# Result stores of the expert blocks issued by GpSimd, and another wait ahead of the down-weight loads

## The chip, the cores and the metric

One core of a Trainium2 chip runs the whole program. The metric is the device time of one execution in microseconds (us). A core has a matrix engine (TensorE, PE in the profile), VectorE (DVE), ScalarE (ACT), GpSimd (POOL) and a sync engine (SP), each with its own instruction stream, tied together by semaphores, and 16 DMA engines that move data between HBM and the on-chip memory. SP, ScalarE and GpSimd can issue DMAs; each has its own DMA queue, and all three queues are served by the same 16 engines.

## The reference

A transformer block on 1024 tokens of width 1024, in float32: an adaptive layer norm, a mixer (a gated linear recurrence and a windowed attention), a residual with a second norm, and a mixture of 32 experts. Only the experts matter here:

```
gate = silu(x_block @ w1[e]); up = x_block @ w3[e]      # 1024 -> 512
y_block = (gate * up) @ w2[e]                            # 512 -> 1024
out = layer_norm(ALPHA * x + gt2 * sum over the token's 2 experts of weight * y)
```

Each token goes to two experts, so 2048 rows are spread over 32 experts. w1, w3 and w2 of one expert are 2 MB each.

## The kernel before

The program first computes the conditioning vectors, the projections, the mixer, the second norm and the routing (up to about 739 us in the profile). The routing makes blocks of 32 rows (BLK) that belong to one expert; there are 78 of them here. The rows of the result have a scratch tensor in HBM, y_d, to which each block's result is stored and from which the closing stage gathers two rows per token.

**Experts.** TensorE walks through the 32 experts in an order that the plan fixes, eight turns of four buffer sets (b = 0 to 3). For each block it computes gate (`gate_done`), up (`up_done`), waits for `hidT_ready`, and computes the down product (`y_done`). Gate and up share line 1620, the down product is line 1631.

**SP loads the weights.** The first four experts are loaded ahead. For each later expert `load_expert` waits until the up weights of the expert in front have landed and until `up_done` says that the old tenant of the set is through, and issues the gate and up loads (`load_gate_up`, line 365). Then it waits until this expert's own gate weights have landed and for `y_done`, and issues the down load (`load_down`, line 368). After the last expert SP loads two norm rows and x2 (4 MB) for the closing stage.

**GpSimd gathers the inputs.** The block's 32 rows are laid out as 128 partitions by 256 columns (four quarters of a row below each other, Q4 = 4). Three input buffers `xg` and three result buffers `yo` are used in turn (TURN = 3). When VectorE has transposed block n's rows (`xT_ready`), GpSimd copies the indices of block n + 3 (line 480) and issues its gather (line 464).

**ScalarE** computes Silu of the gate (line 736), then waits until VectorE has scaled the block's result (`y_scaled`), and issues the store of `yo[s]` to y_d (line 738), 128 KB per block.

**VectorE**, per block: the product of gate and up and its transposes (lines 1197, 1199), the transpose of the next block's rows (1202), and the scaling of the down product into `yo[s]` (1205). Ahead of the last it waits for `y_out[s]`, the landing of the store of three blocks before. After the last block it waits for all stores and raises `blocks_out` (line 1211).

**The store's pattern** writes from 128 partitions to HBM rows cut into quarters:

```python
act.dma_start(y_d[bass.ds(j * (TURN * BLK) + s * BLK, BLK), :].rearrange("r (q c) -> q r c", q=Q4),
              yo[s]).then_inc(y_out[s], 16)
```

**Clears.** Much earlier GpSimd clears the part of y_d that no block may fill, in eight DMAs (line 449, `y_cleared`), and ScalarE waits for them before the mixer's main loop.

**Closing stage.** GpSimd gathers two rows per token for eight tiles of tokens (line 489), TensorE adds them by weight (1648, 1649), VectorE and ScalarE norm them, and SP stores the result.

Of the kernel before, what the change touches and what calls it, by code (L numbers as in the profile page):

```python
# [17 lines left out]
P = 128  # L18
# [3 lines left out]
NT = T // P  # L22
# [14 lines left out]
BLK = 32  # L37
Q4 = P // BLK
# [6 lines left out]
TURN = 3  # L45
# [9 lines left out]
def block_kernel(nc, x, c, w_in, b_in_row, b_in_cols, w_out, hg_lower_cols, hg_norm, attn_sinks, rel_bias,  # L55
# [5 lines left out]
    with ctx:  # L61
# [3 lines left out]
        def sem(name):  # L65
            return ctx.enter_context(nc.semaphore(name))
# [15 lines left out]
        def slot(s):  # L82
            return ring[:, s * SLOT:(s + 1) * SLOT]
# [12 lines left out]
        def part(n):  # L96
            cut[0] += n
            assert cut[0] <= 17792, cut[0]
            return area[:, cut[0] - n:cut[0]]
# [17 lines left out]
        xin = [part(D) for _ in range(2)] + [ring[:, 4 * SLOT + t * D:4 * SLOT + (t + 1) * D] for t in range(NT - 2)]  # L117
# [40 lines left out]
        xg, yo = [part(QW) for _ in range(2)], [part(QW) for _ in range(2)]  # L158
# [67 lines left out]
        def bank(b, n=1):  # L226
            return ps[:, b * 512:(b + n) * 512]
# [5 lines left out]
        y_d = nc.dram_tensor("y_d", [MAX_BLOCKS * BLK, D], f32).ap()  # L233
# [33 lines left out]
        w1_in, w3_in, w2_in = ([sem(f"{n}_in{b}") for b in range(SETS)] for n in ("w1", "w3", "w2"))  # L267
# [3 lines left out]
        gate_done, up_done, silu_out, hid_ready, hidT_ready, y_done, y_scaled = (sem(n) for n in (  # L271
            "gate_done", "up_done", "silu_out", "hid_ready", "hidT_ready", "y_done", "y_scaled"))
        y_out = [sem(f"y_out{s}") for s in range(TURN)]
        blocks_out, y_cleared, ys_in = sem("blocks_out"), sem("y_cleared"), [sem(f"ys_in{t}") for t in range(NT)]
# [21 lines left out]
        def arrived(eng, name):  # L296
            s, n = place[name]
            eng.wait_ge(piece_in[s], 16 * n)
# [16 lines left out]
        def _(sp):  # L315
# [47 lines left out]
            def load_gate_up(b, e):  # L363
                for W, src, arrived_in in ((W1[b], w1, w1_in[b]), (W3[b], w3, w3_in[b])):
                    sp.dma_start(pieces(W), src[e].rearrange("o q p w -> (o p) q w")).then_inc(arrived_in, 16)  # L365

            def load_down(b, e):
                sp.dma_start(pieces(W2[b]), w2[e].rearrange("o q p w -> (o p) q w")).then_inc(w2_in[b], 16)
# [23 lines left out]
            def load_expert(b, p, turn):  # L392
                e = sp.value_load(orderi[0:1, bass.ds(p, 1)], min_val=0, max_val=NE - 1)
                last = sp.value_load(bendi[0:1, bass.ds(p - SETS, 1)], min_val=1, max_val=MAX_BLOCKS)
                sp.wait_ge(w3_in[b - 1], turn * 16 + (16 if b else 0))
                sp.wait_ge(up_done, last)
                load_gate_up(b, bass.ds(e, 1))
                sp.wait_ge(w1_in[b], turn * 16 + 16)
                sp.wait_ge(y_done, last)
                load_down(b, bass.ds(e, 1))  # L400

            with sp.Fori(1, NE // SETS) as i:
                for b in range(SETS):
                    load_expert(b, i * SETS + b, i)
# [19 lines left out]
        @block.gpsimd  # L424
        def _(pool):
            nc.gpsimd.memset(ones[:], 1.0).then_inc(set_up, 1)
            nc.gpsimd.memset(keep[:], 1.0).then_inc(filled, 1)
            nc.gpsimd.memset(slot_tok[:, MAX_BLOCKS:], 0).then_inc(set_up, 1)
            nc.gpsimd.memset(eps, EPS)
            nc.gpsimd.memset(mean[:], 1.0 / P).then_inc(set_up, 1)  # L430
            pool.wait_ge(filled, 1)
            nc.gpsimd.memset(keep[:].rearrange("p (c s) -> p c s", s=CHUNK)[:, :, 0:1], 0.0).then_inc(set_up, 1)
            pool.wait_ge(set_up, 4)

            pool.wait_ge(trep_read, AH)
            pool.dma_start(diffs_d, trep).then_inc(diffs_out, 16)
            pool.wait_ge(diffs_out, 16)
            skewed = bass.AP(tensor=diffs_d.tensor, offset=P - 1, ap=[[AH * DIFFS - 1, P], [DIFFS, AH], [1, BAND]])
            pool.dma_start(bias, skewed).then_inc(bias_in, 16)

            for r in range(4):
                pool.wait_ge(row_ready, r + 1)
                pool.dma_start(gates_d[r // 2:r // 2 + 1, (r % 2) * 512:(r % 2 + 1) * 512], rowbuf[0:1, :]).then_inc(row_out, 16)

            pool.wait_ge(xn_ready, NT)
            nc.gpsimd.memset(xin[0], 0.0).then_inc(filled, 1)
            pool.wait_ge(filled, 2)
            for n in range(NT):
                pool.dma_start(y_d[(NT + NT + n) * P:(NT + NT + n + 1) * P, :], xin[0]).then_inc(y_cleared, 16)

            pool.wait_ge(rows_in, 16 * 7)
            arrived(pool, "wo0")
            for i, s in enumerate((0, 3)):
                if i:
                    pool.wait_ge(piece_in[3], 16 * 8)
                for m in range(4):
                    w = slot(s)[:, m * D:(m + 1) * D]
                    nc.gpsimd.tensor_tensor(w, w, gt1, ALU.mult).then_inc(wo_scaled, 1)  # L458

            for b in range(2):  # L460
                pool.wait_ge(n2_out[b], 16 * NT // 2)

            def gather(s):
                nc.gpsimd.indirect_dma_start(
                    out=xg[s], out_offset=None, in_=n2_d,
                    in_offset=bass.IndirectOffsetOnAxis(ap=pick[:, s:s + 1], axis=0)).then_inc(xg_in[s], 16)

            pool.wait_ge(plan_ready, 1)
            turns = pool.value_load(turned[0:1, 3:4], min_val=1, max_val=MAX_BLOCKS // TURN)
            picks = pool.alloc_register("picks")  # L470
            pool.reg_mov(picks, 2)
            pool.wait_ge(table_ready, 1)
            nc.gpsimd.tensor_copy(pick[:], slot_tok[:, 0:TURN]).then_inc(pick_ready, 1)
            pool.wait_ge(pick_ready, 1)
            for s in range(TURN):
                gather(s)
            with pool.Fori(0, turns) as j:
                for s in range(TURN):
                    pool.wait_ge(xT_ready, j * TURN + s + 1)
                    nc.gpsimd.tensor_copy(pick[:, s:s + 1], slot_tok[:, bass.ds(j * TURN + s + TURN, 1)]).then_inc(pick_ready, 1)  # L480
                    pool.wait_ge(pick_ready, picks)
                    pool.reg_add(picks, picks, 1)
                    gather(s)


            pool.wait_ge(blocks_out, 1)
            for t in range(NT):
                for ch, buf in enumerate((ya, yb)):
                    nc.gpsimd.indirect_dma_start(
                        out=buf[t], out_offset=None, in_=y_d,  # L490
                        in_offset=bass.IndirectOffsetOnAxis(ap=sloti[:, ch, t:t + 1], axis=0)).then_inc(ys_in[t], 16)
            pool.wait_ge(tail_rows, 16 * 2)
            for t in range(NT - 1):
                pool.wait_ge(gained, t + 1)
                nc.gpsimd.tensor_tensor(ya[t], ya[t], b2, ALU.add).then_inc(fin_ready, 1)
# [3 lines left out]
        def _(act):  # L499
# [136 lines left out]

            act.dma_start(gt1, gates_d[0:1, :].broadcast_to([P, D])).then_inc(rows_in, 16)
            act.dma_start(g1, ln1_g.broadcast_to([P, D])).then_inc(norm_in, 16)
            act.wait_ge(y_cleared, 16 * NT)
            for period in range(UNITS + 1):  # L640
                u = period - 1
                for part3 in range(3):
                    n = 3 * period + part3
# [89 lines left out]
            with act.Fori(0, turns) as j:  # L733
                for s in range(TURN):
                    act.wait_ge(gate_done, j * TURN + s + 1)
                    nc.scalar.activation(sl, bank(2)[:, 0:P], ACT.Silu).then_inc(silu_out, 1)  # L736
                    act.wait_ge(y_scaled, j * TURN + s + 2)
                    act.dma_start(y_d[bass.ds(j * (TURN * BLK) + s * BLK, BLK), :].rearrange("r (q c) -> q r c", q=Q4),
                                  yo[s]).then_inc(y_out[s], 16)

            act.wait_ge(blocks_out, 1)
            nc.scalar.preload_act_table_set("natural_log_exp_and_others")
# [10 lines left out]
        def _(dve):  # L753
# [235 lines left out]
            for period in range(UNITS + 1):  # L989
                u = period - 1  # L990
                h = u // 2
                for part3 in range(3):
                    n = 3 * period + part3
# [96 lines left out]
            for t in range(NT):  # L1090
# [8 lines left out]
                r = rbuf[t % 2]  # L1099
# [84 lines left out]
            dve.wait_ge(plan_ready, 1)  # L1184
            turns = dve.value_load(turned[0:1, 3:4], min_val=1, max_val=MAX_BLOCKS // TURN)
            dve.sem_inc(y_scaled, 1)
            for s in range(TURN):
                dve.sem_inc(y_out[s], 16)
            dve.wait_ge(xg_in[0], 16)
            V.transpose(xT, xg[0]).then_inc(xT_ready, 1)  # L1190
            with dve.Fori(0, turns) as j:
# [523 lines left out]
```

## Time and profile before

| | us |
|---|---|
| median of 3 runs | 1402.44 (1400.69 to 1402.57) |
| the profiled execution | 1398.71 |
| its span, first to last instruction | 1396.6 |
| TensorE busy in the span | 1152.5 (83%) |
| VectorE busy | 626.9 (45%) |
| ScalarE busy | 230.8 (17%) |
| GpSimd busy | 155.8 (11%) |
| share of DMA on the chain that ended last | 37% |
| moved to and from HBM | 308.58 MB, 221 GB/s over the span |

Busy times of the engines do not add up to the span; what sets the end is read from the chain that ended last, which is followed back from the last instruction. The DMA share of a window is the mean busy share of the 16 DMA engines; as the packets' times overlap a little, it can be slightly over 1. In the DMA queues, q1 is SP's, q10 is ScalarE's and q0 is GpSimd's.

### The profile page before, as it was taken

To read this page: it belongs to the slowest core of one execution; us is meant where nothing else is said; L and a number is where in the kernel's file an instruction comes from. 1 tells how busy PE (TensorE), PEld (TensorE's weight loads), DVE (VectorE), ACT (ScalarE), POOL (GpSimd) and SP (SyncE) were. 2 spreads that over 40 slices of the span, in tenths; PEclk is the share of its full clock that TensorE was granted. 3 is DMA by queue.
4 is the path that set the end of the run, shared out by engine and by line. 5 is a ranking of instruction groups with operands and counts; after the bars stand their busy time and mean duration, and the time that the engine had idled before them with its cause. 6 is when DMAs were issued, how large, how long until landed. Compare 5 with 4: busy or idle time off the path is not lost.

```text
span 1396.6 us, 35665 instructions
## 1 busy us (share of the span) xinstructions
PE 1152.5 (83%) x15274; PEld 767.6 (55%) x15275; DVE 626.9 (45%) x1540; ACT 230.8 (17%) x463; POOL 155.8 (11%) x216
## 2 busy tenths in 40 slices
PE   5899999899999997999937888888766887687553
PEld 3435455445555554545536777777645775575421
DVE  4656577626666666379672222222211222121137
ACT  1200032324444442112210000000000000000012
POOL 0000100020000002000002111111100111011044
PEclk9998999999999999999958999999977999798767
DMA  9956510210000024043299899899999999989973
GB/s 324 338 182 241 199 42 1 97 54 0 1 1 0 1 61 151 0 125 136 90 398 353 317 354 364 336 357 345 340 340 376 348 352 337 376 350 357 363 300 129
DMA packets 101367, 308.58 MB, mean 221 GB/s; under 512 B 9050, under 2 KB 20474, under 8 KB 101196
## 3 DMA queue, kind: packets, MB, share of 16 engines
q1 hardware_dynamic: 74224, 255.86, 48.5%
q10 hardware_dynamic: 19292, 26.83, 5.5%
q0 software_dynamic: 7808, 25.31, 4.9%
q8 instruction: 27, 0.44, 0.1%
q14 instruction: 16, 0.13, 0.0%
HBM read 279.66 MB, written 28.33 MB: 221 GB/s over the span
## 4 chain that ended last, share of the span: by engine, by line
PE 43%; DMA 37%; DVE 12%; ACT 3%; issue 3%; SPq 1%; ACTq 1%; POOL 0%; DVEq 0%; POOLq 0%
DMA ring<-in_w 17%; PE ps L1330 14%; DMA area<-in_w 10%; DMA hx<-in_w 8%; PE ps L1562 6%; PE ps L1620 3%; PE ps L1463 3%; PE ps L1411 3%; PE ps L1491 2%; PE ps L1631 2%; PE ps L1296 2%; PE ps L1445 1%; SPq L365 1%; DVE small L903 1%; DMA y_d<-small 1%
## 5 line engine op out<-in xcount | busy, mean ns | idle before, releaser
L1330 PE MATMUL ps<-hx,ring 128*128 128x512 f32 x544 | 262.1, 621 | 5.0 <-DVE hx L859 4.2
L1620 PE MATMUL ps<-ring,keep 128*32 128x128 f32 x5248 | 164.7, 285 | 25.3 <-DMA ring<-in_w 17.0
L1620 PEld LDWEIGHTS ps<-ring,keep 128*32 128x32 f32 x5248 | 155.0, 115 | 37.5 <-DMA ring<-in_w 20.2
L1330 PEld LDWEIGHTS ps<-hx,ring 128*128 128x128 f32 x544 | 100.9, 197 | 108.5 <-issue 107.6
L1197 DVE TENSOR_TENSOR ones<-mean,ps 128x64 f32<-128x64 f32 x156 | 31.4, 201 | 276.2 <-PE ps L1620 269.1
L1631 PE MATMUL ps<-ring,area 128*32 128x256 f32 x1312 | 86.8, 408 | 51.0 <-DVE area L1199 33.3
L1631 PE MATMUL ps<-area 128*32 128x256 f32 x1184 | 78.2, 405 | 47.3 <-DVE area L1199 28.8
L736 ACT ACTIVATE mean<-ps 128x128 f32<-128x128 f32 x78 | 21.7, 278 | 574.2 <-PE ps L1620 514.7
L1631 PEld LDWEIGHTS ps<-ring,area 128*32 128x32 f32 x1312 | 48.3, 115 | 79.7 <-issue 66.7
L1562 PE MATMUL ps<-ring 128*128 128x512 f32 x192 | 86.0, 605 | 1.4 <-DVE area L1100 1.4
L1631 PEld LDWEIGHTS ps<-area 128*32 128x32 f32 x1184 | 43.8, 115 | 72.6 <-issue 60.9
L1620 PE MATMUL ps<-hx,keep 128*32 128x128 f32 x2560 | 78.3, 281 | 5.3 <-DMA hx<-in_w 5.3
L1411 PEld LDWEIGHTS ps<-area 128*128 128x128 f32 x448 | 57.2, 191 | 41.9 <-DVE area L929 23.0
L1620 PEld LDWEIGHTS ps<-hx,keep 128*32 128x32 f32 x2560 | 74.7, 114 | 9.8 <-DMA hx<-in_w 6.6
L1205 DVE TENSOR_TENSOR area<-ps,area 128x256 f32<-128x256 f32 x52 | 22.1, 425 | 117.5 <-PE ps L1631 89.2
L1620 PE MATMUL ps<-area,keep 128*32 128x128 f32 x2176 | 66.4, 280 | 5.4 <-DMA area<-in_w 5.4
L1620 PEld LDWEIGHTS ps<-area,keep 128*32 128x32 f32 x2176 | 62.9, 113 | 9.5 <-DMA area<-in_w 6.7
L1411 PE MATMUL ps<-area 128*128 128x64 f32 (+1 forms) x448 | 58.2, 272 | 9.8 <-DVE area L929 9.2
L1463 PE MATMUL ps<-ring,hx 128*128 128x512 f32 x128 | 61.2, 613 | 4.5 <-DVE area L963 4.5
L1562 PEld LDWEIGHTS ps<-ring 128*128 128x128 f32 x192 | 36.7, 195 | 45.5 <-issue 43.3
L480 POOL COPY pick<-slot_tok 128x1 int32 x78 | 14.4, 184 | 416.8 <-DVE keep L1202 413.6
L458 POOL TENSOR_TENSOR ring<-ring,area 128x1024 f32<-128x1024 f32 x8 | 19.1, 2414 | 352.2 <-DMA ring<-in_w_out 232.3
(268 smaller groups left out, 1437.8 us busy)
## 6 DMA issues: line engine op xcount, KB each, us to landing
ring<-in_w SPq DMA_DIRECT2D x48, 2048.0 KB, 13.6
area<-in_w SPq DMA_DIRECT2D x32, 2048.0 KB, 16.9
hx<-in_w SPq DMA_DIRECT2D x16, 2048.0 KB, 18.9
ring<-in_ada_w SPq DMA_DIRECT2D x12, 2048.0 KB, 9.7
ring<-in_w_in SPq DMA_DIRECT2D x5, 2048.0 KB, 11.9
y_d<-area ACTq DMA_DIRECT2D x52, 128.0 KB
y_d<-area POOLq DMA_DIRECT2D x8, 512.0 KB, 13.1
area<-in_x ACTq DMA_DIRECT2D x8, 512.0 KB, 3.8
```

The costliest lines, as they stand in the source:

```text
L458: nc.gpsimd.tensor_tensor(w, w, gt1, ALU.mult).then_inc(wo_scaled, 1)
L736: nc.scalar.activation(sl, bank(2)[:, 0:P], ACT.Silu).then_inc(silu_out, 1)
L1197: V.tensor_tensor(hid[:, f], sl[:, f], bank(3)[:, f], ALU.mult).then_inc(hid_ready, 1)
L1205: V.tensor_tensor(yo[s], bank(6)[:, 0:QW], gt2, ALU.mult).then_inc(y_scaled, 1)
L1296: last = M(bank(2 + n % 2), lhsT=cond_wide[:, k, :], rhs=view(f"ada{n}")[:, k, :], start=(k == 0), stop=(k == KD - 1))
L1330: last = M(bank(z % 2), lhsT=stationary[:, k], rhs=hT[:, k, half * HALF:(half + 1) * HALF], start=(k == 0), stop=(k == KD - 1))
L1411: last = M(bank(4 + s % 2)[:, i * n:(i + 1) * n], lhsT=a[:, i * P:(i + 1) * P], rhs=rhs, start=True, stop=True)
L1463: M(bank(0), lhsT=hT[:, k, i * P:(i + 1) * P], rhs=view("hi")[:, k, :], start=(k == 0), stop=(k == KD - 1))
L1491: step = M(bank(half), lhsT=mixT[:, m, t * P:(t + 1) * P], rhs=wo[m // 4][:, m % 4, half * HALF:(half + 1) * HALF], start=(m == EARLY_M[0] ...
L1562: last = M(bank(2 * (t % 2) + half), lhsT=mixT[:, m, t * P:(t + 1) * P], rhs=wo[m // 4][:, m % 4, half * HALF:(half + 1) * HALF], start=(m ...
L1620: last = M(o[g * BLK:(g + 1) * BLK, 0:P], lhsT=xT[:, k * BLK:(k + 1) * BLK], rhs=W[:, k, g * P:(g + 1) * P], start=(k == 0), stop=(k == KD ...
L1631: last = M(bank(6)[q * BLK:(q + 1) * BLK, 0:QW], lhsT=hidT[:, k * BLK:(k + 1) * BLK], rhs=w2v[:, k, q * QW:(q + 1) * QW], start=(k == 0), ...
```

## The change

The stores of the blocks' results move from ScalarE's loop to GpSimd's, behind the gather of the same turn. The wait ahead of the down load names the landing of the down weights of the expert in front in place of the own gate weights. VectorE no longer gives the three `y_out` semaphores their first 16; the last three of the eight clears do, and those who waited for all clears wait for both.

```diff
@@ load_expert (SP)
                 load_gate_up(b, bass.ds(e, 1))
-                sp.wait_ge(w1_in[b], turn * 16 + 16)
+                sp.wait_ge(w2_in[b - 1], turn * 16 + (16 if b else 0))
                 sp.wait_ge(y_done, last)
                 load_down(b, bass.ds(e, 1))
@@ clears (GpSimd)
             for n in range(NT):
-                pool.dma_start(y_d[(NT + NT + n) * P:(NT + NT + n + 1) * P, :], xin[0]).then_inc(y_cleared, 16)
+                cleared = y_cleared if n < NT - TURN else y_out[n - NT + TURN]
+                pool.dma_start(y_d[(NT + NT + n) * P:(NT + NT + n + 1) * P, :], xin[0]).then_inc(cleared, 16)
@@ ahead of the blocks (GpSimd)
+            pool.wait_ge(y_cleared, 16 * (NT - TURN))
+            for s in range(TURN):
+                pool.wait_ge(y_out[s], 16)
             pool.wait_ge(plan_ready, 1)
@@ the blocks (GpSimd)
                     gather(s)
+                    pool.wait_ge(y_scaled, j * TURN + s + 2)
+                    pool.dma_start(y_d[bass.ds(j * (TURN * BLK) + s * BLK, BLK), :].rearrange("r (q c) -> q r c", q=Q4),
+                                   yo[s]).then_inc(y_out[s], 16)
@@ ahead of the mixer's loop (ScalarE)
-            act.wait_ge(y_cleared, 16 * NT)
+            act.wait_ge(y_cleared, 16 * (NT - TURN))
+            for s in range(TURN):
+                act.wait_ge(y_out[s], 16)
@@ the blocks (ScalarE)
                     nc.scalar.activation(sl, bank(2)[:, 0:P], ACT.Silu).then_inc(silu_out, 1)
-                    act.wait_ge(y_scaled, j * TURN + s + 2)
-                    act.dma_start(y_d[bass.ds(j * (TURN * BLK) + s * BLK, BLK), :].rearrange("r (q c) -> q r c", q=Q4),
-                                  yo[s]).then_inc(y_out[s], 16)
@@ ahead of the blocks (VectorE)
             dve.sem_inc(y_scaled, 1)
-            for s in range(TURN):
-                dve.sem_inc(y_out[s], 16)
```

## Rows read from the trace of the kernel before

**Rows 1.** The chain that ended last: start us, us, engine or DMA, tile, line.

```profile
749.05 3.53 PE ps L1620 x128
...
755.35 3.53 PE ps L1620 x128
...
823.91 17.11 DMA area<-in_w
...
1322.74 3.68 PE ps L1631 x32
1327.03 10.20 DMA y_d<-small
```

**Rows 2.** A window: length, busy us of each engine (instructions), TensorE clock, DMA share, GB/s.

```profile
823.44:1311.32 487.88, 378.40 (x10272) 315.40 (x10272) 101.85 (x390) 17.78 (x64) 75.50 (x130) 0.92 0.93 353
```

**Rows 3.** DMA queues and one issue, 820 to 1325 us: packets, MB, share; KB, us to landing.

```profile
q1 hardware_dynamic: 40529, 160.80, 83.2%
q10 hardware_dynamic: 8820, 8.76, 4.9%
q0 software_dynamic: 3168, 8.65, 4.8%
...
area<-n_d,pick POOLq DMA_INDIRECT x44, 5.7
```

**Rows 4.** Short windows: length, TensorE clock, DMA share, GB/s.

```profile
945.00:955.00 10.00, 1.00 1.02 400
955.50:957.50 2.00, 1.00 0.40 156
...
975.50:978.00 2.50, 1.00 0.30 117
```

**Rows 5.** SP's DMA issues in order of time, 935 to 985 us.

```profile
956.24 0.37 SPq L368 DMA_DIRECT2D ring<-in_w  x1
...
977.30 0.37 SPq L368 DMA_DIRECT2D area<-in_w  x1
```

**Rows 6.** DMA queues of 902.83 to 922.83 us, then of 1063.07 to 1080.33 us.

```profile
q1 hardware_dynamic: 1584, 6.29, 80.6%
...
q10 hardware_dynamic: 395, 0.39, 5.5%
...
q1 hardware_dynamic: 1586, 6.30, 96.8%
...
q10 hardware_dynamic: 109, 0.11, 1.8%
```

**Rows 7.** DMA of 1327 to 1338 us: GB/s in 40 slices, the store's queue.

```profile
GB/s 447 387 387 447 462 402 417 402 447 402 432 372 447 432 398 309 127 82 101 123 78 134 93 82 130 93 89 123 86 119 67 63 45 34 19 34 0 0 0 0
...
q10 hardware_dynamic: 132, 0.13, 3.4%
```

**Rows 8.** Instructions that write y_d: ns min/median/max, first and last start.

```profile
L738 ACTq DMA_DIRECT2D y_d<-area x52: 554/554/1195, 749.7 to 1309.2; - x52
...
L449 POOL DMA_DIRECT2D y_d<-area x8: 531/533/582, 159.5 to 163.2; - x8
```

**Rows 9.** GpSimd in order of time, 751 to 756 us, idle time before in brackets.

```profile
754.05 0.18 POOL L480 COPY pick<-slot_tok 128x1 int32 x1 [4.38 <-DVE keep L1202]
755.00 0.98 POOL L464 DMA_INDIRECT small<-n_d,pick  x1 [0.77 <-POOL pick L480]
```

**Rows 10.** GpSimd's DMA queue and issues, 80 to 240 us.

```profile
q0 software_dynamic: 1280, 4.20, 6.5%
...
y_d<-area POOLq DMA_DIRECT2D x8, 512.0 KB, 13.1
gates_d<-area POOLq DMA_DIRECT2D x4, 2.0 KB, 5.3
```

**Rows 11.** VectorE's waits, 823 to 1340 us: us in total, times, longest.

```profile
DVE area L1205 <- DMA y_d<-area: 28.3, 8, 4.5
DVE small L1205 <- DMA y_d<-small: 14.4, 4, 4.3
```

## The prediction

> **What bounds the kernel now.** I read the chain that ended last first. From 743 to 823 us it is TensorE's: block after block of 6.30 us, while the first experts' weights are already there. From 823.91 us on each link is a DMA of weights from HBM, one expert every 17 to 21 us; the last expert's down weights are waited for until 1322.74 us. Then comes a 10.2 us wait for the last result store, and after it the closing stage of about 59 us [rows 1]. So the stage to look at is 823.44 to 1322.74 us, 499.3 us, in which the eighth to the thirty-second expert (25) are loaded and 66 blocks gathered (3168 packets of 48 each) [rows 3]. TensorE, VectorE, ScalarE and GpSimd have slack there; a faster one is worth nothing unless it changes what the DMA engines do.
>
> The DMA engines look full (share 0.93 [rows 2]), but are not quite. When all are fed the window shows 1.02 and 400 GB/s. Once per expert the share falls to 0.40 for 2 us or to 0.30 for 2.5 us [rows 4]: 5 to 6 of 16 engines at work. The dips sit where the sync engine is about to issue (956.24, 977.30 [rows 5]), while it waits for a transfer that most engines have finished and a few have not. So a minority of engines is late, and a landing waits for the latest.
>
> Why a minority? Count packets. The weights' queue (q1) has about 3970 bytes per packet, and an expert's three transfers are 1584 packets: 3 x (512 of 4 KB + 16). A gather has 48: 32 of 4 KB + 16. I take the 16 for completions, one per engine. ScalarE's store queue (q10) has 993 bytes per packet, and the single store of 1327 to 1338 us has 132: 128 of 1 KB + 4 [rows 3, 6, 7]. Four completions: I read that each store runs on four engines only. Its pattern on the HBM side begins with a dimension of four (Q4). These four carry their sixteenth of the weights and a quarter of every store. The last window agrees: after weights and x2 have passed at 370 to 460 GB/s, the rate falls to about 100 GB/s, a quarter of the engines, for 6 us more [rows 7].
>
> Time per packet, from the shares of 820 to 1325 us: weights 0.832 x 505 us x 16 / 40529 = 166 ns, store 45 ns, gather 122 ns [rows 3]; all below is divided by the full share, 1.02. An expert's weights are 99 packets per engine: 16.1 us. A gather is 3 per engine: 0.36 us. A store is 33 on four engines: 1.44 us there, 0.36 us averaged over 16. Check: on a loaded engine an expert costs 16.1 + 3 x 1.80 = 21.5 us with three blocks in its time, 17.9 with one; two windows with the same 1584 and 1586 weight packets took 20.00 us (395 store packets, three stores) and 17.26 us (109, about one) [rows 6]. The model is 4 to 7% long and its slope too steep (1.80 against 1.37 us per block), the pattern right.
>
> **The change part by part.** *Stores on GpSimd.* ScalarE loses 78 issues of 0.55 us and a wait for VectorE's result; its next Silu waits for TensorE anyway. GpSimd gains 78 issues. Its own direct DMA issue is 0.53 us, its gather 0.98 us with 0.77 us before it, its index copy 0.18 us [rows 8, 9]: together 2.5 us of a 6.3 us block. Queued behind its new wait for `y_scaled` is the next gather. That is issued some 2.5 us later than now, lands 5.7 us after [rows 3], and is used three blocks (18.9 us) on: cover about 10 us. Cost nothing; without the cover 2.5 us a block.
>
> The gain is in the engines. The rows show no GpSimd DMA of this shape. The nearest: in 80 to 240 us its queue (q0) moves eight 512 KB clears and four 2 KB rows in 1280 packets = 8 x (128 + 16) + 4 x (16 + 16), sixteen completions each [rows 10], and a gather of the same 1 KB runs goes out as 4 KB packets on all sixteen [rows 3]. So I take it that the stores no longer load always the same four. Bounds: spread evenly, a store costs 0.36 us per engine as small packets, 0.3 us as large ones; on four fixed engines 1.44 us as now, or 9 packets x 166 ns = 1.5 us if packed.
>
> Even: 25 x 16.1 + 66 x (0.36 + 0.36) = 450 us. By share: 0.93 x 499.3 / 1.02 = 455 us. I take 453, 46 us less than 499.3. Perfect balance will not be reached: the window with one store took 17.26 us, 0.4 us over its even cost of 16.8. For 0.2 us lost per expert I take off 5: **41 us**. Does TensorE become the bound? 66 blocks x 6.30 = 416 us, under 458; an expert of eight blocks takes 50 us, three experts' loads into the other buffers 3 x 16.1 + 8 x 0.72 = 54 us. No, but it is near. Before 823 us nothing is gained: those loads are released by TensorE.
>
> The Trainium skill, "DMA: Bandwidth & Descriptors", section "Why a DMA increments its semaphore by 16 and not by 1", has the number of engines set by the outermost dimension of both patterns; ScalarE's queue takes the lowest-numbered ones, GpSimd's a run of neighbours that moves on from DMA to DMA, with all 16 signing. By that rule the trace's counts of 4 and 16 completions agree, and a store costs 0.36 us on average as in the sum.
>
> *VectorE's waits for a store.* Twelve waits, 42.7 us in all, longest 4.5 us [rows 11]: the buffer comes round after three blocks, so these stores take 19 us and more, lined up in their own queue. They go. By themselves they are worth nothing, as the chain is DMA there; if only the weights came faster they would be late next.
>
> *The last store.* 10.2 us from issue to landing, its end in the 6 us lag of the four engines [rows 1, 7]. It will still start under x2's 4 MB: 4.4 us of queue (a gather's 5.7 less its own transfer) and about 3 us for its packets taken in turn with x2's, 7.5 us. **3 us** gained; bounds 0 and 6. The gathers of the closing stage follow it; x2 has landed by then in both.
>
> *Down weights after the down weights in front.* The sync engine waits for an earlier landing than that of the own gate weights, so it issues one transfer earlier, never later. The order of transfers stays, the wait for `y_done` guards the buffer as before, and behind it stand only the next expert's gate and up. For the late engines this is worth nothing now, as they always have work. With even engines the old rule leaves one transfer (5.4 us) of cover, the new two. The thin place stays at gate and up, issued on the landing of the up weights under one down transfer. I put the edit at 0 to 3 us and take 0.
>
> *Clears on `y_out`, increments removed.* The clears are issued by 164 us [rows 8] and land hundreds of us before the blocks; the waits for them are long satisfied: 0.
>
> Sum: 41 + 3 = 44 us. The profiled execution took 1398.7 us (span 1396.6), so 1354.7; the median of the runs is 3.7 us above it, which gives **1358 us**.
>
> **The rivals.** *Same four engines (0.09).* If GpSimd's queue also puts each store on four fixed engines, it costs 1.44 us there as before and only the last store's order changes: 1399 to 1404 us. For it: the pattern with the four in front is unchanged. Against it: every GpSimd DMA seen has sixteen completions. The Trainium skill, same page, section "Issuing engines are not separate DMA queues", says that DMAs from any engine run on the same 16 and that spreading them saves issue time only; by that rule the time would be this rival's.
>
> *Half the gain (0.10).* The engines are late for another reason as well, or the thin place leaves dips once no store holds an engine back; a third to three quarters of 41 is kept: 1370 to 1390 us. For it: the model is 4 to 7% long.
>
> *Slower (0.07).* Four fixed engines, and the store in packets of 4 KB: 1.5 us against the 1.37 measured per block less the gather's 0.36, so 0.1 to 0.5 us more per store. 66 x that is 7 to 33 us: 1409 to 1435. It decides as soon as a store holds its four engines longer than the present one.
>
> *The forecast (0.74)*: 1346 to 1368 us. Upper end: 10 us more of imbalance. Lower end: the 46 in full, 6 for the last store, 4 more if the share route is long.
>
> **How the numbers follow.** The range takes the forecast's own and the half gain, 1346 to 1390. A measurement of this kernel tells 0.2% (2.8 us) from no change. Faster 0.74 + 0.10 = 0.84, same 0.09, slower 0.07.
>
> **What would show it.** No packets of ScalarE's queue in the blocks; GpSimd's with 48 to 150 more per block. An expert with three blocks near 18.5 us in place of 20.0, with one near 17. The dips to 0.3 gone, the stage's share near 1.0. No wait of VectorE for `y_d` in the blocks; the last down weights waited for until about 1282 us; the last store under 8 us. I am wrong if the dips stay as deep (same four engines), if they stay only at the gate and up issues (cover, not engines), or if VectorE waits for gathers.

## The result and the profile after

The changed kernel takes 1332.2 us, the median of three runs (1323.74 to 1333.6), against 1402.44: a ratio of 0.9487, 95% interval 0.9458 to 0.9516. Run again later beside the kernel before it gave 0.9508 (0.947 to 0.9545). Forecast were 1358 us and a range of 1346 to 1390. The sign and the four late engines came out, the size did not: 70 us were gained where 44 were forecast, and the time lies below the range. The profiled execution took 1332.2 us, with a span of 1330.5.

Read first as before: the chain that ended last.

```profile
867.03 3.74 PE ps L1624 x128
917.83 18.39 DMA ring<-in_w
936.24 17.79 DMA ring<-in_w
...
1249.31 16.27 DMA area<-in_w
1265.70 2.58 PE ps L1635 x32
1269.40 6.97 DMA y_d<-small
```

L1624 and L1635 are the lines L1620 and L1631 of before. TensorE stays on the chain until 917.83 us instead of 823.91 [rows 1]; then come weights, now one expert every 17.4 us ((1249.31 - 917.83) / 19), where it was every 20.0 us ((1322.74 - 823.91) / 25). The last down weights are waited for until 1265.70 us in place of 1322.74.

The same stage in two windows (length, busy us of TensorE, its weight loads, VectorE, ScalarE and GpSimd, TensorE's clock, DMA share, GB/s):

```profile
826.24:1265.70 439.46, 363.27 (x10401) 308.83 (x10401) 102.89 (x395) 18.02 (x65) 127.82 (x196) 0.98 1.03 400
743.00:826.24 83.24, 71.80 (x2048) 62.38 (x2044) 18.93 (x73) 3.60 (x13) 24.47 (x38) 0.97 0.89 334
```

The first window is the stage that took 499.3 us. Its share is 1.03 and its rate 400 GB/s, which before only the stretches between dips had [rows 4]. The dips are gone. The GB/s in 40 slices show it, first before (820 to 1325 us, slices of 12.6 us), then after (820 to 1270 us, slices of 11.3 us):

```profile
GB/s 356 363 349 371 328 365 334 349 376 316 353 375 321 378 298 340 370 320 371 399 366 350 353 323 360 331 359 364 310 367 376 387 350 381 293 359 355 362 363 375
```

```profile
GB/s 347 398 400 402 401 401 402 403 362 392 400 403 402 401 402 401 403 401 400 406 404 402 400 402 403 403 401 400 402 404 405 402 403 401 401 400 404 401 404 406
```

The one low slice left (362) is another matter: until 915.1 us the sync engine waited for TensorE to free a buffer, 14.3 us long.

The DMA queues and two of the issues of 820 to 1270 us (packets, MB, share; KB each, us to landing), which answer to [rows 3]:

```profile
DMA packets 53723, 179.74 MB, mean 399 GB/s; under 512 B 9869, under 2 KB 9869, under 8 KB 53723
q1 hardware_dynamic: 40859, 162.07, 91.4%
q0 software_dynamic: 12864, 17.68, 11.2%
...
y_d<-area POOLq DMA_DIRECT2D x44, 128.0 KB, 7.3
...
y_d<-small POOLq DMA_DIRECT2D x23, 128.0 KB, 7.2
```

ScalarE's queue is gone. Of q0's packets 67 x 48 = 3216 are gathers; the other 9648 over 67 stores are 144 each. These are not the 128 pieces of 1 KB with 16 completions that the count suggests: the first line has no packet between 512 B and 2 KB. By the trace's packet records of the whole execution, the 78 stores have 9984 packets of 1 KB less than before (78 x 128), and 2496 of 4 KB (78 x 32), 7488 of 16 bytes (78 x 96) and 936 of 4 bytes (78 x 12) more. So a store now is 32 packets of 4 KB with all the data, 96 of 16 bytes, whose purpose no run shows, and 16 completions of 4 bytes. Before it was 132: 128 of 1 KB and 4 completions. So all sixteen engines now sign for a store, as they did for GpSimd's clears [rows 10]. That agrees with the Trainium skill, "DMA: Bandwidth & Descriptors", section "Why a DMA increments its semaphore by 16 and not by 1": GpSimd's DMAs get a completion from all sixteen, ScalarE's only from those that carry data. The count says who signs; which engines carry the data only the experiments can say.

What GpSimd pays (ns min/median/max, first and last start), beside [rows 8]:

```profile
L489 POOL DMA_DIRECT2D y_d<-area x52: 762/762/772, 753.1 to 1253.9; - x52
...
DMA to landing us min/median/max: 4.2/7.2/15.8
```

VectorE's twelve waits for stores within the blocks, 42.7 us before [rows 11], are gone. What is left is the wait for the last store, 7.9 us where it was 10.6.

The sync engine's issues of two experts' loads (two transfers each at L365, gate and up; one at L368, down), beside [rows 5]:

```profile
947.62 0.93 SPq L365 DMA_DIRECT2D hx<-in_w  x2
954.04 0.37 SPq L368 DMA_DIRECT2D area<-in_w  x1
965.56 0.95 SPq L365 DMA_DIRECT2D area<-in_w  x2
971.03 0.37 SPq L368 DMA_DIRECT2D area<-in_w  x1
```

The down load follows gate and up after 6.4 and 5.5 us. Before it followed after 13.4 us, at 956.24 [rows 5], where gate and up had gone out at:

```profile
942.87 0.93 SPq L365 DMA_DIRECT2D ring<-in_w  x2
```

So the second edit also does what its text says. Whether it is worth anything is the first question to the runs.

**Where the 66.1 us of the span went.** Up to the first gather's issue the kernels do the same work, and it came at 736.08 us instead of 733.07: 3.0 lost. From there to the start of the DMA-bound stage it is 90.2 us against 90.4. The stage: 439.5 against 499.3, 59.8 gained. From the start of the last down product to VectorE's go-ahead after the last store 10.9 us against 14.7: 3.8 gained, the store's landing 6.97 us after issue against 10.20. The rest of the closing stage 53.9 against 59.1: 5.2 gained. Sum -3.0 + 0.2 + 59.8 + 3.8 + 5.2 = 66.0.

The 5.2 us do not lie in the work. VectorE's last instruction starts 47.7 us after that go-ahead before and 47.4 us after it in the changed kernel. What differs is what follows it. VectorE's last instruction before (start us, us):

```profile
1385.14 3.25 DVE L1250 TENSOR_TENSOR ring<-ring 128x1024 f32<-128x1024 f32 x1
```

And after:

```profile
1323.97 3.24 DVE L1254 TENSOR_TENSOR ring<-ring 128x1024 f32<-128x1024 f32 x1
```

From its end to the end of the span it is 1396.6 - 1388.4 = 8.2 us before, and 1330.5 - 1327.2 = 3.3 us after. In both, the last bytes of `out` have passed some 2.5 us after VectorE's end. What differs is a stretch behind them, in which no engine and no DMA is busy (length, busy times, clock, DMA share, GB/s; before, then after):

```profile
1390.89:1396.60 5.71, 0.00 (x0) 0.00 (x0) 0.00 (x0) 0.00 (x0) 0.00 (x0) 0.50 0.00 0
```

```profile
1329.71:1330.50 0.79, 0.00 (x0) 0.00 (x0) 0.00 (x0) 0.00 (x0) 0.00 (x0) 0.50 0.00 0
```

### The profile page after: what moved, and what is told of

It is laid out like the page before. It is cut to its first block, busy times and chain, and to the rows that moved or that the text cites. A ratio compares the mean times of both kernels' runs of the same rounds, so it can differ in the third digit from the quotient of the medians.

```text
span 1330.5 us, 35639 instructions
## 1 busy us (share of the span) xinstructions
PE 1133.8 (85%) x15274; PEld 757.9 (57%) x15275; DVE 627.0 (47%) x1540; ACT 230.8 (17%) x463; POOL 218.4 (16%) x294
## 4 chain that ended last, share of the span: by engine, by line
PE 52%; DMA 29%; DVE 12%; ACT 3%; issue 3%; ACTq 1%; POOL 0%; DVEq 0%; POOLq 0%; SPq 0%
PE ps L1334 14%; DMA ring<-in_w 13%; DMA area<-in_w 13%; PE ps L1624 7%; PE ps L1566 6%; PE ps L1635 4%; PE ps L1467 4%; PE ps L1415 3%; PE ps L1495 2%; PE ps L1300 2%; PE ps L1449 1%; DVE small L909 1%; PE ps L1554 1%; DMA ring<-in_ada_w 1%; DVE ring L1242 1%
## 5 line engine op out<-in xcount | busy, mean ns | idle before, releaser
L1624 PE MATMUL ps<-ring,keep 128*32 128x128 f32 x5248 | 156.5, 277 | 11.3 <-DVE keep L1194 7.7
L1624 PEld LDWEIGHTS ps<-ring,keep 128*32 128x32 f32 x5248 | 149.5, 112 | 20.0 <-issue 13.7
L1635 PE MATMUL ps<-ring,area 128*32 128x256 f32 x1312 | 81.0, 387 | 37.8 <-DVE area L1203 35.1
L1635 PE MATMUL ps<-area 128*32 128x256 f32 x1184 | 75.4, 394 | 38.6 <-DVE area L1203 29.7
L1635 PEld LDWEIGHTS ps<-ring,area 128*32 128x32 f32 x1312 | 46.6, 111 | 63.2 <-issue 49.0
L1635 PEld LDWEIGHTS ps<-area 128*32 128x32 f32 x1184 | 43.1, 111 | 61.8 <-issue 49.4
L1624 PE MATMUL ps<-hx,keep 128*32 128x128 f32 x2560 | 75.1, 274 | 2.1 <-DMA hx<-in_w 2.1
L1624 PEld LDWEIGHTS ps<-hx,keep 128*32 128x32 f32 x2560 | 72.1, 111 | 5.4 <-DMA hx<-in_w 2.4
L489 POOL DMA_DIRECT2D y_d<-area x52 | 39.7, 763 | 209.5 <-DVE area L1209 204.8
L1624 PE MATMUL ps<-area,keep 128*32 128x128 f32 x2176 | 64.7, 277 | 5.5 <-DMA area<-in_w 5.5
L1624 PEld LDWEIGHTS ps<-area,keep 128*32 128x32 f32 x2176 | 61.4, 112 | 9.4 <-DMA area<-in_w 6.7
## 6 DMA issues: line engine op xcount, KB each, us to landing
ring<-in_w SPq DMA_DIRECT2D x48, 2048.0 KB, 11.7
```

What stands on the lines that cost most here:

```text
L489: pool.dma_start(y_d[bass.ds(j * (TURN * BLK) + s * BLK, BLK), :].rearrange("r (q c) -> q r c", q=Q4), yo[s]).then_inc(y_out[s], 16)
L1624: last = M(o[g * BLK:(g + 1) * BLK, 0:P], lhsT=xT[:, k * BLK:(k + 1) * BLK], rhs=W[:, k, g * P:(g + 1) * P], start=(k == 0), stop=(k == KD ...
L1635: last = M(bank(6)[q * BLK:(q + 1) * BLK, 0:QW], lhsT=hidT[:, k * BLK:(k + 1) * BLK], rhs=w2v[:, k, q * QW:(q + 1) * QW], start=(k == 0), ...
```

## The experiments

Times are medians; ratios are to the kernel before on the same chip, with 95% intervals. "The stage" is here, for comparison of any two kernels, from the first gather's issue to the last block's store in the profile: 594.0 us before, 533.3 after.

### Which of the two edits

**Only the stores moved.** Against the changed kernel:

```diff
-                sp.wait_ge(w2_in[b - 1], turn * 16 + (16 if b else 0))
+                sp.wait_ge(w1_in[b], turn * 16 + 16)
```

> The changed kernel with the old wait ahead of the down loads (own gate weights), so only the stores are moved. Engines theory (a store no longer holds back the same four DMA engines, and that is the whole gain): 1330 to 1338 us, the changed kernel's time, expert period 17.5 us, DMA share 1.02. Rival (the part of the gain beyond my forecast comes from the earlier down loads): 1345 to 1362 us, with short dips of the DMA share at the down loads.

1333.52 us, 0.950 (0.9456 to 0.9544), stage 532.1. The whole gain is there without the second edit.

**Only the wait changed**, the same line the other way, in the kernel before.

> The kernel before with only the new wait ahead of the down loads. Engines theory: the late engines always have work, so 1398 to 1403 us, expert period 20 us with three blocks, the dips still there but shorter or moved, since the others run ahead further. Rival (the weights' queue runs dry because the down load is issued late): most of the gain, 1335 to 1365 us.

1392.27 us, 0.9936 (0.9915 to 0.9957), stage 585.9. So the edit by itself gains 9 us where I had put 0 (at most 3), and the expected 1398 to 1403 us were missed. The issues, one short window, and the weights' queue of 820 to 1250 us:

```profile
961.65 0.93 SPq L365 DMA_DIRECT2D hx<-in_w  x2
968.13 0.37 SPq L368 DMA_DIRECT2D area<-in_w  x1
```

```profile
920.00:921.00 1.00, 1.00 (x44) 1.00 (x40) 0.42 (x1) 0.00 (x0) 0.89 (x1) 1.00 0.26 102
```

```profile
q1 hardware_dynamic: 34974, 138.90, 81.8%
```

The down load goes out 6.5 us after gate and up, but the dips remain, a quarter of the engines at 102 GB/s: an earlier issue does not balance the engines. The gain comes in small steps: gate and up of the eighth expert are issued 0.9 us earlier than before (822.58 against 823.44 us), those of the last 8.5 us (1289.97 against 1298.46), about 0.3 us per expert. The two gains do not add: with the stores moved the edit is worth nothing (1332.2 against 1333.5). What the trace adds is the time that a weight packet holds its engine: 0.818 x 430 us x 16 / 34974 = 161 ns, where it was 166. Over the 99 packets per engine of 25 experts that is about 12 us, an estimate that covers the 8 us by which the stage is shorter. With the stores moved a packet takes 161 ns with either wait, which agrees with the edit being worth nothing there. Why the packets get shorter was not settled.

### Queue or engines

The change moves the stores to another queue and, by the packet counts, off four fixed engines. These runs leave the queue alone and change the number of engines.

**One store over the whole block on ScalarE.** The HBM side of the pattern no longer begins with a dimension of four. Each 1 KB piece goes to another place within its block, so the experts' part of the output is mixed up; bytes and pieces are those of before.

```diff
-                    act.dma_start(y_d[bass.ds(j * (TURN * BLK) + s * BLK, BLK), :].rearrange("r (q c) -> q r c", q=Q4),
+                    act.dma_start(y_d[bass.ds(j * (TURN * BLK) + s * BLK, BLK), :].rearrange("r (q c) -> (r q) c", q=Q4),
```

> The kernel before, stores still issued by ScalarE, old wait; only the HBM side of the store is written as 128 runs of 1 KB one behind the other in place of four by 32 runs, so the quarters of a row land in other places of y_d than the closing gathers look for (the result of the experts is mixed up; bytes and run lengths are the same). Engines theory: 144 packets per store in place of 132 (128 + 16 completions), spread over all engines, 1328 to 1342 us. Rival (it is the queue that matters, ScalarE's against GpSimd's): 1398 to 1404 us with the store waits of VectorE still there.

1323.75 us, 0.9454 (0.9426 to 0.9483), stage 525.1. Its DMA of 820 to 1250 us:

```profile
GB/s 350 414 412 408 408 410 410 408 292 416 408 408 411 409 408 412 408 408 410 408 410 408 408 410 410 408 408 411 409 407 411 409 409 408 411 408 408 410 410 409
...
q1 hardware_dynamic: 39491, 156.84, 90.7%
q10 hardware_dynamic: 9504, 8.65, 5.9%
```

9504 packets over 66 stores are 144, 128 and sixteen completions, on ScalarE's own queue. The whole gain is there without GpSimd and without the second edit; the time is below the 1328 to 1342 us expected.

**Four stores of 32 rows each on ScalarE**, with every piece where it was:

```diff
-                    act.dma_start(y_d[bass.ds(j * (TURN * BLK) + s * BLK, BLK), :].rearrange("r (q c) -> q r c", q=Q4),
-                                  yo[s]).then_inc(y_out[s], 16)
+                    for q in range(Q4):
+                        act.dma_start(y_d[bass.ds(j * (TURN * BLK) + s * BLK, BLK), q * QW:(q + 1) * QW],
+                                      yo[s][q * BLK:(q + 1) * BLK, :]).then_inc(y_out[s], 16)
```

> The kernel before, stores issued by ScalarE, old wait; each store is cut into four DMAs of 32 rows by 1 KB (one quarter of the columns each), and the three store semaphores count 64 per block. Engines theory: outermost dimension 32 on both sides, so each runs on all 16 engines: 4 x (32 + 16) = 192 packets per block, 12 per engine in place of 33 on four; 3 more small packets per engine and block than the changed kernel, 66 x 3 x 0.045 = 9 us at the most: 1332 to 1345 us. Rival (queue): 1398 us or more, as ScalarE's queue then has more DMAs.

1328.23 us, 0.9484 (0.9469 to 0.950), stage 525.9; 192 packets per block, 4 x (32 + 16). This too is below the expected times (1332 to 1345 us), and here the result is right.

**The same with the second edit.**

> The four small stores per block on ScalarE, with the new wait ahead of the down loads as well. Engines even: the wait is worth nothing then, as in the run with the stores alone: 1322 to 1330 us, the best of the kernels with the right result. Rival (the wait adds its 9 us here too): 1315 to 1320 us.

1330.77 us, 0.950 (0.9463 to 0.9537), stage 527.0, just above the span of times expected. With even engines the edit adds nothing, here as with the stores on GpSimd.

**Eight engines, and two**, on ScalarE, the pieces again in another order within the block and the output mixed up:

```diff
-                    act.dma_start(y_d[bass.ds(j * (TURN * BLK) + s * BLK, BLK), :].rearrange("r (q c) -> q r c", q=Q4),
+                    act.dma_start(y_d[bass.ds(j * (TURN * BLK) + s * BLK, BLK), :].rearrange("r (q c) -> (r q) c", q=Q4).rearrange("(n k) c -> k n c", k=8),
```

and k=2 for two.

> The kernel before (ScalarE's stores, old wait), the HBM side of the store a pattern whose outermost dimension is 8, over 1 KB runs (rows land elsewhere in y_d, so the experts' result is mixed up; bytes and run length are the same). Engines theory: eight engines, 128 + 8 = 136 packets per store, 17 per loaded engine: 0.75 us in place of 1.46 per block. With an expert's weights at 15.5 us (as measured in the changed kernel) the loaded engines need 25 x 15.5 + 66 x (0.36 + 0.75) = 461 us, against 508 with four: 47 us less than before, 1350 to 1362 us. Rival (anything but the old pattern is good, or the bytes set the time): as with sixteen, 1320 to 1332 us.

Eight: 1355.66 us, 0.9669 (0.964 to 0.9698), stage 549.5. Its last store, alone in its queue from 1287 to 1297 us, is 128 packets and 8 completions:

```profile
q10 hardware_dynamic: 136, 0.13, 3.7%
```

> As the run with eight, but the outermost dimension is 2. Engines theory: two engines, 128 + 2 = 130 packets per store, 65 per loaded engine, 2.87 us per block: 25 x 15.5 + 66 x (0.36 + 2.87) = 601 us, 93 us more than with four: 1480 to 1510 us, more if the stores' own queue becomes the bound (65 packets in turn with 65 of the weights are 13 us per store, over the 7.6 us per block). Rival (bytes, or the queue): 1400 us.

Two: 1529.05 us, 1.0909 (1.0873 to 1.0945), stage 720.5. Its rate from 820 to 1250 us and its store queue in that time, in which 47 stores were issued; then the shares of the chain that ended last, and the issue of a store (ns min/median/max):

```profile
GB/s 231 65 410 406 373 370 289 390 277 360 232 57 48 41 332 406 375 373 317 109 259 399 379 239 330 344 363 231 276 360 392 275 363 235 59 52 184 411 406 340
...
q10 hardware_dynamic: 6037, 6.09, 4.1%
```

```profile
PE 57%; ACTq 16%; DVE 13%; DMA 6%; issue 4%; ACT 3%; DVEq 0%; POOL 0%; POOLq 0%
...
L738 ACTq DMA_DIRECT2D y_d<-area x52: 528/1246/8953, 753.0 to 1450.4; - x52
```

A store is 128 packets of 1 KB again, with 2 completions by the packet records. With two engines late the rate falls to about 50 GB/s, an eighth of 400; with four it fell to about 100, a quarter. But late weight loads are not what sets this kernel's time. DMA is 6% of its chain, where it was 37%. What stands there is the issue of the store by ScalarE (ACTq, L738), which takes up to 9.0 us in place of 0.55 and so holds back the next Silu, and with it TensorE. That the crowded store queue of two engines holds up the issue is likely, but not shown. It is a second path, which the expectation of 1480 to 1510 us named without giving it a time.

The argument therefore rests on four, eight and sixteen engines: the same bytes on the same queue, stage 594.0, 549.5 and 525.1 us. For eight I had expected 47 us less than with four, worked out from the packets on the loaded engines, and 44.5 came. With the queue alone changed (1333.5 us) and the number of engines alone changed (1323.8 and 1328.2 us) giving the same gain, a fixed group of loaded engines is shown as the cause.

### Does GpSimd's queue move on from engine to engine?

**The two-engine pattern on GpSimd**: k=2 in the changed kernel (pieces in another order, output mixed up, as above).

> The changed kernel (GpSimd's stores), with the same pattern of outermost dimension 2. If GpSimd's queue moves on from engine to engine, or spreads any store over sixteen: 1325 to 1345 us and 144 packets per store, as in the changed kernel. If it uses fixed engines for a given pattern: as ScalarE's with two, about 100 us over the kernel before or more.

1349.94 us, 0.9646 (0.9615 to 0.9678). Stage 550.7. Its rate, packets, and the queues of the weights and of GpSimd, 820 to 1250 us:

```profile
GB/s 381 381 381 390 384 382 390 385 381 387 388 382 384 393 381 382 390 388 379 393 395 406 383 382 389 386 380 389 388 381 382 392 397 393 389 388 381 383 393 381
...
DMA packets 57874, 166.21 MB, mean 387 GB/s; under 512 B 17354, under 2 KB 17354, under 8 KB 57874
...
q1 hardware_dynamic: 37583, 149.28, 90.7%
q0 software_dynamic: 20291, 16.93, 12.7%
```

The pattern that made the kernel 130 us slower on ScalarE costs about 20 us over the changed kernel here (0.9646 against 0.9487 and 0.9508), and there is not one dip. So the data is not on two fixed engines. Two things were not as expected: the time (1325 to 1345 us) and the packets, 272 per store in place of 144, which are the same 32 of 4 KB with the data, 224 of 16 bytes and 16 completions.

The rate is lower but even. From the two profiles I estimate where it went. A weight packet takes 166 ns in place of 161, which is 12 us over 25 experts. The packets of GpSimd's queue take 0.11 us more per block and engine (0.127 x 430 / 63.4 against 0.112 x 450 / 67), which is 7 us over 66 blocks. The stage is 17 us longer. Why the weight packets take longer is not shown.

The rule, from the same section of the Trainium skill, that GpSimd's DMAs go to a run of neighbouring engines that moves on with each DMA, fits these rows. So would a store spread over all sixteen every time. The landing does get later as the leading dimension falls (5.5, 7.2 and 9.6 us with the whole block, four and two), as it would with fewer engines per store, but the 16-byte packets grow with it.

**Whole-block pattern, on GpSimd** (`"r (q c) -> (r q) c"` in the changed kernel, output mixed up), and beside it **the changed kernel again.**

> The changed kernel, its stores on GpSimd with the HBM side as 128 runs one behind the other (rows land elsewhere in y_d, the experts' result is mixed up). Moving-run theory: GpSimd's stores of four engines are even only on average, which costs the 5 to 8 us between the changed kernel and the even stores on ScalarE; with all sixteen in every store they go: 1322 to 1328 us. Rival (GpSimd's queue itself costs them, by its descriptors or its 144 packets): as the changed kernel beside it, 1330 to 1334 us.

> The changed kernel once more, beside the others on the same chip: 1330 to 1334 us by either theory.

1325.49 us, 0.9463 (0.9423 to 0.9503), and the changed kernel 1331.04 us, 0.9508 (0.947 to 0.9545): the intervals overlap. The stages in the profiles are 527.3 and 533.5 us. The store queue of the first, 820 to 1250 us:

```profile
q0 software_dynamic: 6381, 17.43, 10.8%
```

It has 48 packets per store, 32 of 4 KB and 16, where the changed kernel has 96 of 16 bytes more; a store lands after 5.5 us, not 7.2. The stages differ by 6 us, but the run cannot say whether the small packets cost them or a store on fewer engines at a time, and the times alone do not separate the two kernels at all. Between the two theories of the expectation it decides nothing.

### How much is there to gain

**No block stores at all**, and no waits for them (`y_d` is cleared in full at the start instead, and the experts' result is missing from the output):

```diff
-                    pool.wait_ge(y_scaled, j * TURN + s + 2)
-                    pool.dma_start(y_d[bass.ds(j * (TURN * BLK) + s * BLK, BLK), :].rearrange("r (q c) -> q r c", q=Q4),
-                                   yo[s]).then_inc(y_out[s], 16)
```

> The changed kernel without the blocks' stores (the experts' result is left out of the output; the closing gathers read zeros, for which the whole of y_d is cleared early, in 16 more clears). Bytes theory (the stage moves its bytes at 402 GB/s): the stage has 8.65 MB less, 21 us less; TensorE's 66 blocks x 6.30 = 416 us are then about equal to the DMA's 413, so 12 to 20 us less than the changed kernel plus the last store's 7 us: 1305 to 1315 us. Rival (the stores cost only what they hold engines back, and that is gone): 1322 to 1330 us, the last store's wait alone.

1311.36 us, 0.9346 (0.9309 to 0.9383). TensorE is on the chain until 1081 us; then the weights' links are 16.1 us:

```profile
1081.26 15.69 DMA area<-in_w
1096.96 16.47 DMA area<-in_w
1113.45 16.10 DMA ring<-in_w
```

From the first gather's issue to the last down product the profile has 508.2 us (735.73 to 1243.97), where the changed kernel's has 529.6 (736.08 to 1265.70): 21.4 us less. 66 stores x 131 KB at 402 GB/s are 21.5 us, so in this stage the stores now cost about their bytes. The whole kernels stand 21 us apart as well, but that is in part chance: the wait for the last store is gone too (8 us), and the closing stage is 10 us longer. Before, the stores cost 91 us in all. (Without stores TensorE sets the end of more blocks, so the agreement is no exact test.)

## Why the prediction was right in kind and too small

**Four late engines: right.** The count of completions, the dips, the lag of the last store, all read from the trace of before, were confirmed by changing the number of engines alone (eight and sixteen) and by changing the queue alone (the stores moved, and the two-engine pattern on GpSimd). Two engines on ScalarE deepened the dips, but another path set that kernel's time. The stage's share went from 0.93 to 1.03, the dips went, VectorE's waits went.

**The step that failed is the size of the stage:** "Time per packet ... 166 ns" and with it "16.1 us" per expert, then 453 and "I take off 5". The stage was forecast at 458 us and took 439.5. The terms as measured:
- A weight packet takes 161 ns, not 166: 0.914 x 450 us x 16 / 40859 = 161.1. An expert's 99 are 99 x 0.1611 / 1.02 = 15.63 us; over 25 experts that is 11.7 us less than forecast.
- The 5 us for imperfect balance were not lost: the share is 1.03 throughout.
- Of my two routes I took a value 3 us above the packet route's 450. With the right packet that route gives 25 x 15.63 + 66 x 0.72 = 438.3 us, 1.2 short.

11.7 + 5 + 3 - 1.2 = 18.5, the whole miss of the stage. The term for stores and gathers was right in size: 0.112 x 450 / 67 / 1.02 = 0.74 us per block against 0.72, though a store goes out as 32 packets of 4 KB and 112 small ones and not as either shape I had bounded. The price of 166 ns was carried over from the kernel before as if it were fixed, and it is not. It does not follow from the evenness of the engines either: with the new wait alone the engines are uneven and a weight packet takes 161 ns; with the two-engine pattern on GpSimd they are even and it takes 166; with sixteen engines on ScalarE it takes 158. What sets it stays open. My own check had shown the model 4 to 7% long against two windows; I noted it and corrected nothing. A simpler sum was open: the stage moves 25 x 6.29 + 66 x 0.262 = 174.5 MB [rows 3, 6], and the rate when all are fed stood in the trace, 400 GB/s [rows 4]. That gives 436 us, 3 off the measured time.

**TensorE as the next bound: right.** It stays on the chain until 917.8 us instead of 823.9, because weights still lie ready from before; but the DMA engines run at about 400 GB/s from 826 us on, with the one slice of 362 ahead of 917.8, so the stage's length is theirs. An expert takes 17.4 us in the mean where I expected 18.5 with three blocks and 17 with one.

**Last store: nearly.** 10.20 to 6.97 us where I had 7.5; the stretch gained 3.8, not 3.

**The wait's edit: right in this kernel, wrong alone.** Nothing beside moved stores (1333.5 against 1332.2), nothing beside four stores (1330.8 against 1328.2), but 9 us on the kernel before. I had put it at 0 to 3, and for the late engines at nothing "as they always have work"; what that left out is that the packets themselves get shorter, 161 ns for 166.

**GpSimd's load: right, prices off.** Its store takes 0.76 us to issue, not 0.53: the row I used [rows 8] is one of a store of whole rows. It waits for VectorE up to 12.8 us, but no block waits for a late gather. Clears: 0, as said.

**The closing stage: not forecast.** 5.2 us were gained after VectorE's last instruction. From its end to the span's end it is 8.2 or 8.3 us in every kernel with the block stores on ScalarE, whatever their pattern, and in the one without block stores 8.5. With them on GpSimd it is 3.3 us in four kernels and 5.0 in the fifth, the whole-block pattern. The last stores of `out` are issued, and their bytes pass, at the same distance in all; why the end behind them comes sooner stays open.

**The sum.** Forecast 1358, measured 1332.2, 25.8 us apart: stage 19.0 (60.0 against 41, with the 0.2 ahead of it), last store 0.8, end 5.2, a later start -3.0, and 3.7 because the profiled execution of before lay that much under its median and that of after did not. Sum 25.7.

**The range.** It ran from 1346 because it allowed the balanced route no error of its own: with 436 us for the stage from the 400 GB/s rows it would have reached 1336, and the unforeseen end lies 5 below that. Of the rivals, "same four engines" fell (no dip with any pattern on GpSimd), "half the gain" fell, and so did "slower". The section "Issuing engines are not separate DMA queues" of the Trainium skill's "DMA: Bandwidth & Descriptors" has a DMA run on the same sixteen engines whoever issues it; that does not carry over to a transfer cut in fewer than sixteen shares, for which it matters who issues it: the pattern of four is 1402 us from ScalarE and 1334 from GpSimd, that of two 1529 and 1350.

**Which version.** The four stores on ScalarE (0.9484) and the change (0.9487 and 0.9508) store every piece where it was, at times that do not differ. The stage of the first is 7.4 us shorter in the profile, its end 4.9 us longer. A whole-block pattern with that order would need another layout of the tile or of `y_d`; it was not tried.

## What to carry to other kernels

When bulk loads bound a kernel and the DMA share stands a few per cent under full, count the packets of each small transfer. On ScalarE's queue the packets beyond the data pieces were the completions, and gave the number of engines that it ran on (4, 8, 16); on GpSimd's they did not, as 16 came with every pattern. A short transfer on few fixed engines costs every bulk load that shares them: here eight engines in place of four were 43 us faster and sixteen 78. Cure it in the pattern or by the queue; an earlier issue of the bulk load does little. And size the cured stage by its bytes over the rate of a stretch in which all engines are fed, not by a packet price from the uneven stage.

## What the runs showed of the hardware

- GpSimd's issue of a direct DMA took a time that goes with its pattern: 0.53 us for a 512 KB clear in whole rows, 0.58 for the block's store as one run of pieces, 0.76 for the pattern with four in front, 0.87 with two in front. ScalarE's is 0.55 with four in front, 0.62 with eight and 0.34 as one run; with two in front its median is 1.2 and its longest 9.0.
- The same 128 KB store leaves GpSimd's queue in 48, 144 or 272 packets by the pattern, and lands after 5.5, 7.2 or 9.6 us. In each, 32 packets of 4 KB carry the data and 16 of 4 bytes complete it; the rest, 0, 96 or 224, are of 16 bytes. On ScalarE the piece stays 1 KB (128 data packets) whatever the number of engines.
- With all engines fed this core moved 400 to 409 GB/s, mostly 402 in the changed kernel and 408 to 410 with the whole-block store on ScalarE.
- The DMA share understates a loss of this kind: 0.93 against 1.03 is 10%, and the stage was 14% longer than it need be (499.3 against 439.5), as a weight packet also held its engine longer, 166 ns against 161. Over the kernels here that time was 157 to 166 ns, and it did not go with how evenly the engines were loaded.
- The span ended 3.3 us after VectorE's last instruction (5.0 with the whole-block pattern) when GpSimd had issued the stores in its loop, 8.2 us when ScalarE had. The difference lies behind the last byte moved.
